# Four more early places for weight blocks, a new order of the steps, and filler products ahead of two late steps

### What does this kernel compute?

```python
def _token_mixer(h, valid, w_in, b_in, ...):
    proj = h @ w_in + b_in
    aq, ak, av, gq, gk, gv, gz, gb, ga, mga, mgb = jnp.split(proj, SPLIT_IDX, axis=-1)
    ya = _sliding_window_sink_attention(aq, ak, av, sinks)
    yb = _gated_deltanet(gq, gk, gv, gz, gb, ga, conv_w, ...)   # causal conv, silu, chunked delta rule, norm, times silu(z)
    merged = jax.nn.sigmoid(mga) * (ya @ w_branch_a) + jax.nn.sigmoid(mgb) * (yb @ w_branch_b)
    return merged @ w_out + b_out

h = _layernorm(h, ln_in_g, ln_in_b)
mix = _token_mixer(h, valid, ...)
h = _layernorm(ALPHA * h + mix, ln1_g, ln1_b)
h = _layernorm(ALPHA * h + (jax.nn.silu(gate) * up) @ w_ffn_out, ln2_g, ln2_b)   # gate, up = split(h @ w_ffn_in)
```

### Which lines change?

Four places of 512 KB are added that are open from the start and close when their memory is first written: over stage (until the first group's sum), zraw and the memory behind it (until the fold of gz), gate_b and gate_a (until the fold of mgb), and sc with the attention buffers behind it (until the values or the first scores). ScalarE and VectorE wait at these points until the last block in the place has been used. The places of the blocks are assigned anew by the same rule. ORDER and INPUT are replaced by other interleavings of the same steps (the two ORDER strings are left out of the diff; the new one holds the same steps of every list). Some work moves between engines: the normalising of tile 0 goes from VectorE to ScalarE, the two halves of the affine of tile 1 swap engines, the last tap of projection 2 goes from ScalarE to VectorE, and the first triangle of logs goes to ScalarE. keep_busy issues 12 products of 128 columns ahead of the gated output's turn and 4 ahead of the second branch product.

```diff
--- before.py
+++ after.py
@@ -53,11 +53,11 @@
 TAIL_OWN = P - OWN
 STATS_BY = "DDDA"
-XHAT_BY = "DDDA"
-TAP_BY = "AAADDAAAAAAAAAAA"
-TRI_BY = "DDDDDDDDDD"
-AFFINE_BY = ("AD", "AD", "AD", "DA")
+XHAT_BY = "ADDA"
+TAP_BY = "AADDDAAAAAAAAAAA"
+TRI_BY = "ADDDDDDDDD"
+AFFINE_BY = ("AD", "DA", "AD", "DA")
 B_BA = 0
@@ -89,7 +89,7 @@
 RAW = 6
 RING = 4
-MORE = {"early_k": 4, "early_v": 4, "h": 8, "kv": 2, "u": 1, "kdec": 1, "xd": 2, "att": 3, "work": 5, "whi": 1}
+MORE = {"h": 8, "kv": 2, "u": 1, "kdec": 1, "xd": 2, "att": 3, "work": 5, "whi": 1}
 C_IDENT, C_INCL, C_GT, C_ONES, C_PAIR, C_HALVES, C_LEVEL = range(7)
 META_LEVELS = META.bit_length() - 1
@@ -131,14 +131,14 @@
 FOLD_LAG = 2
-BUSY_O, BUSY_Y, BUSY_MERGED, BUSY_MIX, BUSY_NORM = 0, 0, 0, 6, 8
-INPUT = "s0 x0 t0z30 s1 a01 a00 x1 s2 t1 a10 a11 h1 h0 x2 s4 t2z1 a20z1 l1 a21z4 m0z2 w0 m1 h2 w1 l2 x4 t4 a40 h4 l4 s3 w2 x3 p00 l0 p01 t3 a31 a30 b0 h3 p10 l3 p11 c00 I w3 c10 C w4 b1"
+BUSY_O, BUSY_Y, BUSY_MERGED, BUSY_MIX, BUSY_NORM = 12, 4, 0, 6, 8
+INPUT = "s0 s1 x0 t0z30 a01 a00 x1 s2 t1 a10 a11 h1 h0 x2 t2z1 s4 a20z1 l1 a21z4 m0z2 h2 w0 m1 l2 w1 x4 t4 a40 h4 l4 s3 l0 w2 x3 p00 p01 w3 t3 a31 a30 b0 h3 p10 p11 c00 C l3 I c10 w4 b1"
 INPUT_KINDS = {"s": "stats", "x": "xhat", "t": "turn", "a": "affine", "h": "hi", "l": "lo", "m": "metamix",
                "b": "bahalf", "p": "kvpart", "c": "kvhalf", "w": "split", "I": "inputs", "C": "consts"}
@@ -272,7 +272,7 @@
...
 def plan():
@@ -344,6 +344,14 @@
 SPLIT_RANK = {b: n for n, b in enumerate(SPLIT)}
+EARLY_PLACES = {"early_k": (NCH - 1, ("silu", 0)), "early_v": (NCH - 1, ("silu", GH)),
+                "early_stage": (1, ("grpend", GROUP_AT["aq", 0])), "early_z": (1, ("fold", GROUP_AT["gz", 0])),
+                "early_gates": (1, ("fold", GROUP_AT["mgb", 0])),
+                "early_att": (1, min(("values",), ("att", 0, 0), key=PLACE.get))}
 def region_slots():
     frees = {("h", 0): ("kvhalf", NKV - 1, 1), ("whi", 0): ("kvhalf", NKV - 1, 1),
@@ -354,8 +362,10 @@
         frees["u", n] = ("delta", "p", n, 1)
         if n < LAST:
             frees["kdec", n] = ("delta", "t", n, 1)
-    regions, at = [("wst", 0, 0, RAW, -1), ("early_k", 0, RAW, NCH - 1, -1),
-                   ("early_v", 0, RAW + NCH - 1, NCH - 1, -1)], RAW + 2 * (NCH - 1)
+    regions, at = [("wst", 0, 0, RAW, -1)], RAW
+    for name, (more, _) in EARLY_PLACES.items():
+        regions.append((name, 0, at, more, -1))
+        at += more
     for (name, n), step in sorted(frees.items(), key=lambda item: PLACE[item[1]]):
         regions.append((name, n, at, MORE[name], PLACE[step]))
         at += MORE[name]
@@ -368,7 +378,8 @@
 def slots_of_blocks():
     free = {start + i: (freed, start + i) for _, _, start, more, freed in REGIONS for i in range(more)}
-    ends = {RAW + i: PLACE["silu", i // (NCH - 1) * GH] for i in range(2 * (NCH - 1))}
+    ends = {start + i: PLACE[EARLY_PLACES[name][1]] for name, _, start, more, _ in REGIONS if name in EARLY_PLACES
+            for i in range(more)}
     slot, before = {}, {}
     for b in WANTED:
         open_ = [s for s in free if s < RAW or b >= B_AKV and DONE_PLACE[b] < ends.get(s, len(STEPS))]
@@ -381,7 +392,7 @@
 SLOT, BEFORE = slots_of_blocks()
 EARLY = {name: max((DONE_RANK[b] for b in WANTED if start <= SLOT[b] < start + more), default=None)
-         for name, _, start, more, _ in REGIONS if name in ("early_k", "early_v")}
+         for name, _, start, more, _ in REGIONS if name in EARLY_PLACES}
 KV_START = {n: start for name, n, start, _, _ in REGIONS if name == "kv"}
 HOME = {s: s for s in range(SLOTS)} | {RAW + i: KV_START[i % (NCH - 1) + 1] + i // (NCH - 1) for i in range(2 * (NCH - 1))}
@@ -633,6 +644,8 @@
         early = {"early_k": slice(0, GH), "early_v": slice(GH, NKV)}
         raws = {"wst": wst, "h": more_h, "xd": more_xd, "att": more_att, "work": more_work}
+        for name, home in (("early_stage", "stage"), ("early_z", "zraw"), ("early_gates", "gate_b"), ("early_att", "sc")):
+            raws[name] = sb(name, [P, 1, D], place[home])
         over_whi = Region(place["whi"], place["hT"])
         rows_sb = over_whi("rows_sb", [P, NROWS - R_BOUT, GW])
         raws["whi"] = over_whi("more_whi", [P, MORE["whi"], D])
@@ -748,6 +761,11 @@
             eng.wait_ge(w_used, DONE_RANK[b] + 1)
+        def wait_early(eng, name):
+            if EARLY[name] is not None:
+                eng.wait_ge(w_used, EARLY[name] + 1)
         def wait_landed(eng, b):
             eng.wait_ge(w_landed[HOME[SLOT[b]]], 16 * LANDINGS[b])
@@ -941,7 +959,7 @@
                     sp.dma_start(srt[:], short.partition_broadcast(P)).then_inc(const_landed, 16)
                     sp.dma_start(cst[:, C_INCL:, :], consts[:, C_INCL:C_EIGHTHS, :]).then_inc(const_landed, 16)
                 name, n, _ = region_of(b)
-                if (name, n) not in open_ and name != "wst" and name not in early:
+                if (name, n) not in open_ and name != "wst" and name not in EARLY_PLACES:
                     if name in ("h", "whi"):
                         if not open_ & {("h", 0), ("whi", 0)}:
                             wait_used(sp, B_KV + NKV - 1)
@@ -1423,9 +1441,8 @@
                 nc.scalar.activation(hs[:], ps[:, bank, :], ACT.Copy).then_inc(taken[bank], 1)
             def silu_of_conv(j):
-                last = {0: EARLY["early_k"], GH: EARLY["early_v"]}.get(j)
-                if last is not None:
-                    act.wait_ge(w_used, last + 1)
+                if j in (0, GH):
+                    wait_early(act, "early_v" if j else "early_k")
                 act.wait_ge(conv_done, j + 1)
                 nc.scalar.activation(kv_meta[:, j, :], cacc[:, j % 2, 0:SQUARE], ACT.Silu)
                 nc.scalar.activation(kv_rest[:, :, j, :], cacc[:, j % 2, META:].rearrange("p (n t) -> p n t", t=P),
@@ -1557,6 +1574,8 @@
                     wait_filled(act, "fold", n - 2)
                 bank = use["acc", n][0]
                 wide = P * turned_tiles(n)
+                if name == "aq":
+                    wait_early(act, "early_stage")
                 nc.scalar.activation(stage[:, n % 2, 0:wide], ps[:, bank, 0:wide], ACT.Copy).then_inc(taken[bank], 1)
             def fold_result(n):
@@ -1576,6 +1595,7 @@
                     nc.scalar.activation(sgate[:, i % 2, 0:nt], gate_and_up(n, nt, 0), ACT.Silu).then_inc(sgate_ready, 1)
             def values():
+                wait_early(act, "early_att")
                 wait_filled(act, "values")
                 bank = use["values",][0]
                 src = ps[:, bank, :].rearrange("p (i t) -> p i t", t=P)
@@ -2034,6 +2054,8 @@
                 wait_filled(dve, *key)
                 if name in ("aq", "gz", "mgb", "mga"):
                     dst = {"aq": aqT, "gz": zraw, "mgb": gate_b, "mga": gate_a}[name]
+                    if name in ("gz", "mgb"):
+                        wait_early(dve, "early_z" if name == "gz" else "early_gates")
                     take(nc.vector.tensor_tensor(dst[:], fold_view(n), bias_of(n), ALU.add), *key)
                 elif name == "wa":
                     dve.wait_ge(gate_tanh, 2)
@@ -2056,6 +2078,8 @@
                     wait_filled(dve, "scores", a)
                     if a:
                         dve.wait_ge(prob_raw, a)
+                    else:
+                        wait_early(dve, "early_att")
                     src = ps[:, use["scores", a][0], 0:2 * WKEYS].rearrange("p (i t) -> p i t", i=2)
                     mask = srt[:, S_MASK:S_MASK + WKEYS].unsqueeze(1).to_broadcast([P, 2, WKEYS])
                     take(nc.vector.tensor_tensor(sc[:], src, mask, ALU.add), "scores", a)
```

(2 more changed lines are left out.)

### What did one profiled run look like?

One profiled execution on the slowest core, in us unless ns is written; L12 is line 12 of the kernel. 1 busy time (PEld: TensorE's weight loads), 2 busy tenths in 40 slices (PEclk: granted clock), 3 DMA queues, 4 the chain that ended last, 5 costly groups with the idle time before them and its releaser, 6 DMA issues.

```text
span 399.4 us, 7259 instructions; the slowest of 8 cores (396.6 to 399.4 us)
## 1 busy us (share of the span) xinstructions
PE 369.5 (93%) x2829; PEld 281.1 (70%) x2829; DVE 207.8 (52%) x454; ACT 165.0 (41%) x425; POOL 25.1 (6%) x34
## 2 busy tenths in 40 slices
PE   6679999999999879997999999999994999999993
PEld 6669998779999879996999566654452573333661
DVE  3875659455877999999345335354047140000003
ACT  1457598769686312234455436644110002101100
POOL 0112000240303000000000000010002000000000
PEclk9658999999999978999599999999996899999997
DMA  6951321611211322319998899998999999999970
GB/s 180 312 181 44 112 103 53 159 53 54 63 69 46 117 79 98 115 60 237 292 322 241 279 315 342 338 323 264 323 332 339 334 314 325 331 343 319 327 261 27
DMA packets 24481, 84.16 MB, mean 211 GB/s; under 512 B 2816, under 2 KB 3712, under 8 KB 24448
## 3 DMA queue, kind: packets, MB, share of 16 engines
q1 hardware_dynamic: 24288, 83.57, 65.3%
q10 hardware_dynamic: 160, 0.13, 0.1%
HBM read 83.42 MB, written 0.26 MB: 210 GB/s over the span
## 4 chain that ended last, share of the span: by engine, by line
PE 69%; DVE 20%; DMA 3%; ACT 3%; issue 2%; SPq 1%; POOL 0%; DVEq 0%; ACTq 0%
PE ps L1051 28%; PE ps L971 12%; PE ps L1231 10%; DVE cacc L1843 4%; DMA wst<-in_wstream 3%; DVE lane_x L2007 3%; PE ps L1016 3%; DVE lane_tmp L2004 2%; PE ps L1210 2%; PE ps L1166 2%; DVE lane_n L1995 2%; PE ps L1064 2%; PE ps L1256 1%; PE ps L1101 1%; PE ps L1253 1%
## 5 line engine op out<-in xcount | busy, mean ns | idle before, releaser
L971 PE MATMUL ps<-hT,whi 128*128 128x264 f32 x512 | 102.1, 297 | 0.9 <-issue 0.9
L971 PEld LDWEIGHTS ps<-hT,whi 128*128 128x128 f32 x512 | 81.5, 194 | 2.3 <-issue 1.9
L971 PE MATMUL ps<-hT,low_wst 128*128 128x264 f32 x256 | 74.0, 289 | 0.0
L971 PEld LDWEIGHTS ps<-hT,low_wst 128*128 128x128 f32 x256 | 49.4, 193 | 0.0
L1843 DVE SCALAR_TENSOR_TENSOR cacc<-cbuf,col,cacc 128x528 f32<-128x528 f32 x48 | 37.6, 785 | 6.8 <-ACT cacc L1452 5.4
L1016 PE MATMUL ps<-tail,wst 128*128 128x68 f32 (+1 forms) x176 | 31.5, 313 | 7.9 <-DMA wst<-in_wstream 4.7
L1016 PEld LDWEIGHTS ps<-tail,wst 128*128 128x128 f32 x176 | 28.3, 225 | 8.9 <-issue 8.5
L1560 ACT ACTIVATE stage<-ps 128x512 f32<-128x512 f32 (+1 forms) x13 | 7.1, 546 | 55.2 <-PE ps L1051 55.2
L1818 DVE TENSOR_TENSOR low_wst<-wst,whi 128x1024 fp32r<-128x1024 f32 x16 | 19.6, 1225 | 13.9 <-ACT whi L1380 13.7
L2050 DVE TENSOR_TENSOR hid<-sgate,ps 128x256 f32<-128x256 f32 (+1 forms) x6 | 2.4, 400 | 42.8 <-ACT sgate L1576 42.8
L1445 ACT ACTIVATE cbuf<-ps,col 128x264 f32<-128x264 f32 x28 | 13.4, 478 | 25.0 <-PE ps L971 24.9
(11 more groups left out here) (337 smaller groups left out, 666.2 us busy)
## 6 DMA issues: line engine op xcount, KB each, us to landing
wst<-in_wstream SPq DMA_DIRECT2D x50, 512.0 KB, 6.2
more_h<-in_wstream SPq DMA_DIRECT2D x32, 512.0 KB, 12.2
more_kv<-in_wstream SPq DMA_DIRECT2D x24, 512.0 KB, 12.3
more_u<-in_wstream SPq DMA_DIRECT2D x11, 512.0 KB, 14.3
more_work<-in_wstream SPq DMA_DIRECT2D x10, 512.0 KB, 15.4
more_kdec<-in_wstream SPq DMA_DIRECT2D x9, 512.0 KB, 11.5
more_att<-in_wstream SPq DMA_DIRECT2D x6, 512.0 KB, 14.4
more_whi<-in_wstream SPq DMA_DIRECT2D x4, 512.0 KB, 14.1
```

The costliest lines, as they stand in the source:

```text
L971: mm = nc.tensor.matmul(dst, w, v[:, k, at:at + n], start=start and m == 0, stop=stop and m == 2)
```

### How fast was the old version?

| | |
|---|---|
| time, median of 3 runs | 402.26 us (401.64 to 404.18) |
| the profiled execution: its own time, its span on the slowest core | 401.23 us, 399.4 us |
| spans of the 8 cores | 396.6 to 399.4 us |
| granted TensorE clock, mean of a core | 0.935 to 0.951 |
| busy in the span: PE, PEld, DVE, ACT, POOL | 369.5, 281.1, 207.8, 165.0, 25.1 us |
| weight stream and all else read from HBM | 83.42 MB, 210 GB/s over the span |
| the chain that ended last, by engine | PE 69%, DVE 20%, DMA 3%, ACT 3%, issue 2% |

### What happened to the run time?

The kernel now needs 0.82% less time.

The changed kernel takes 399.01 us against 402.26 us, a ratio of 0.9918 with a 95% interval of 0.9898 to 0.9937: 3.3 us less. The profiled execution took 397.46 us; its spans are 392.1 to 395.6 us (before 396.6 to 399.4 us) at a granted clock of 0.947 to 0.962. On the chips of the later runs the clock of some cores fell for long stretches in every kernel, the one before too, so medians tell little there, and the text compares the spans of the cores whose mean granted clock was 0.94 or more (52 cores of the seven executions measured here: 395.3 us).

A forecast was written before the change was run, and what follows sets the result against it. VectorE was taken to set the pace before 190 us, and nearly unbroken TensorE work after. From 402.3 us, 3.2 us for the held clock and 1.0 us for order and shares gave 398.1, predicted as 398.0 us, range 393.0 to 403.0.

The forecast's parts named there:

- The pause at the turn was the place: At the gated output's turn, TensorE works 1.77 of 7.5 us from 299 to 306.5; the clearest gain was forecast there.
- Twelve unread products hold the clock and save 3.2 us: Behind the gated output's turn: if the clock holds, 6.4 us of work from 306.6 to 313 take 3.2 us.
- shorter than TensorE had stood idle when the clock fell: At the turn, twelve products of 3.4 us shorten the pause from about 5.7 to 2.3 us, less than that idle time.
- its way to 406 us: Convolutions on VectorE 4 to 5 us later and unread products ending too early; slower by over 1% had chance 0.12.
- The four products ahead of the second branch hide: Ahead of the second branch product, four unread products were to hide behind VectorE's gating, at no cost.
- The four places save nothing by themselves: In the weight stream, new places give no time of their own, as no product waits for weights there.
- They let the stream end up to 6.5 us earlier: At the weight stream's end: four blocks of 0.52 MB at 325 GB/s, 1.6 us each, land up to 6.5 us earlier.
- The new order and the moved shares act before 190 us and give 1 us there: Before 190 us they fill TensorE's pauses and let VectorE finish convolutions earlier: 1 us, with an uncertainty of several.
- the last block land at about 387 us, some 4 us before the last product: At the kernel's end, the weight stream's last block lands about 4 us before the last product, so TensorE waits for no weights.

### Why was the prediction right in its number and wrong in its cause?

The kernel became 0.8% faster, 399.0 us, where 398.0 us was forecast. The main cause is the new order of the steps. Its tail lays real products of the attention branch into TensorE's wait for the gated output. An edit of the tail alone, on the kernel before, took the span of undisturbed cores (those whose mean granted clock was 0.94 or more) from 397.8 to 395.4 us, 2.4 us, with the turn, TensorE's transposition of the gated output, 4.0 us earlier. What the change has beyond that edit and its unread products gave 2.3 us more on another chip (397.9 to 395.6 us). That is the order ahead of the tail with two more steps in the tail, the shares moved between engines and the new places, and nothing was found for the places. The two gains come from different chips and are not meant to add up to the 3.3 us of the result.

**The pause at the turn was the place: right.** TensorE waited 5.8 us for VectorE there. After, it waits 0, and the first late norm starts 6.3 us earlier (319.7 for 326.0 us). Real work fills about half of the pause, which saves time; the twelve unread products fill the other 2.9 us, which saves none by itself: with them left out, TensorE waits 2.84 us again, and the turn starts at 299.9 against 299.6 us (one chip). The prediction counted only the clock of the 6.4 us behind the pause (3.2 us) and left out that the new order moves real work into the pause.

**Twelve unread products hold the clock and save 3.2 us: wrong, the step that failed.** With the products alone on the kernel before, TensorE still waited 3.0 us, the granted clock was 0.53 and 0.50 (the 1.2 GHz level) in the windows from 303 to 309 us, and the kernel was 1.3 us slower (399.1 for 397.8 us). Two things were wrong in the step. The twelve were put at 3.4 us, from 282 ns each, but that is one of the two overlapping records of a product, and the twelve took 2.94 us, so 3.0 us of the pause were left and not 2.3. And the inference from "shorter than TensorE had stood idle when the clock fell" to "the clock holds" was unsound. In the changed kernel, where real work has shortened the pause and the twelve reach to its end, the clock stays at 1.00 from the turn to the norm on all eight cores of its first trace. But the stretch from the turn to the norm takes 21.7 us with the unread products and 21.8 us without them (means of eight cores of one chip), so what they return in clock the four behind the turn cost again, and no gain of theirs was resolved: 395.6 us with them and 394.5 us without on cores at 0.94 or more, 403.8 and 405.1 us on the slowest core. The prediction had named unread products that end too early as one part of its way to 406 us, and with the products alone that part came true; the other part, convolutions later by 4 to 5 us, did not (the last key and value product came 1.1 us earlier). With the tail alone, which leaves 2.8 us of waiting, the clock fell on core 0 and held on core 1, and core 0 reached the norm 1.7 us later. Core 0's two windows at 0.82 and 0.61 make (0.18 + 0.39) x 3 us x 2 = 3.4 us at half clock, of which half, 1.7 us, is lost. The Trainium skill, "TensorE: Matmul & The Clock Gate", section "HAM oscillation — how this bites in real kernels", reckons the cost of the low clock in the same way, as the throttled time times (1 - 1.2/2.4); the trace agrees. For the case that it describes, thin products that wait for transfers, the same section names a restructured loop as the remedy, which does the products together ahead of the wait; here too the reordering is what paid.

**The four products ahead of the second branch hide: wrong.** They stand on the path: 2.07 us at half clock in the run with the products alone, 1.16 us in the changed kernel, each time with the real product starting as they end.

**The four places save nothing by themselves: right. They let the stream end up to 6.5 us earlier: wrong.** The change without its new places had the turn and the norm at the same 298.2 and 319.7 us and undisturbed cores at 393.7 us, so no gain of the places was found; the places alone gave 398.1 for 397.8 us. Their lead was four blocks at 186 us and none at 300 us (106.1 blocks landed, and 106.2 in the run on the same chip that had only the unread products), and the last landing came at 386.3 us with the places alone and at 386.4 us in that other run. A place holds its block until TensorE has read it. With the places alone the share of the stream from 200 to 220 us was 0.71, where the kernel before had 0.89 (means of eight cores). That it stood still for want of a free place is the reading of these shares; the runs did not isolate it.

**The new order and the moved shares act before 190 us and give 1 us there: right in part, but undersized, and most of what the order gives lies behind 190 us.** The last key and value product came 1.1 us earlier and the inverses 0.8 us. From the inverses to the turn, the stretch shrank from 117.6 us before to 114.1 us with the tail alone and to 111.9 us in the changed kernel. So some 2 us more come from the rest of the order or the moved shares. They do not come from the products or the places: the stretch is 112.5 us with the unread products left out as with them (one chip), 112.3 us with the places left out, and 115.2 us in the kernel before with the tail and the products alone. One difference is where the low clock lies. On core 1 the granted clocks of the three windows of 4 us from 188 to 200 us were 0.82, 0.50 and 0.50 before and 0.89, 0.50 and 0.75 after, while from 180 to 184 us it was 1.00 before and 0.61 after. In the changed kernel's trace six cores have that early fall and take 111.6 us from the inverses to the turn; the two that have it only behind the inverses take 113.0 us. Ahead of the inverses VectorE sets the pace, and behind them TensorE does, so the low clock has moved to where it costs less. That accounts for 1.4 us on six of the cores; no run isolated it, and what else shortens the stretch stays open.

**What was not in the sum: the end gives 3.1 us back.** From the norm to the last group product the kernel before takes 64.4 us, the changed one 67.5 us, both at a granted clock of 1.00. The prediction had the last block land at about 387 us, some 4 us before the last product. The slack was half of that. On core 5 of the kernel before the stream still moves 33 GB/s in this window:

```profile
388.00:390.00 2.00, 2.00 (x22) 1.34 (x20) 0.00 (x0) 0.00 (x0) 0.00 (x0) 1.00 0.08 33
```

The last landing came at 388.3 us (mean of the 8 cores) and the last group product started at 390.4 us. In the changed kernel, whose TensorE is 6.3 us earlier at the norm, the last landing came at 386.1 us, and TensorE reaches its last weights before they have landed:

```profile
379.75 1.08 PE L1069 MATMUL ps<-more_work,hid 128*64 128x256 f32 x8 [0.64 <-DMA more_work<-in_wstream]
381.02 1.08 PE L1069 MATMUL ps<-more_work,hid 128*64 128x256 f32 x8 [0.19 <-DMA more_work<-in_wstream]
383.51 1.08 PE L1069 MATMUL ps<-more_work,hid 128*64 128x256 f32 x8 [1.41 <-DMA more_work<-in_wstream]
```

(core 0 of the changed kernel.) Such waits behind the norm are 1.3 to 2.6 us a core, 1.9 us in the mean; the profile puts the other 1.2 us of the loss down to no wait. So the number held by luck. It counted 3.2 us for a clock that the unread products were to hold and 1 us for the order; it omitted the gain of the filled pause and this loss, and they offset each other: -0.8 at the inverses, -5.7 from there to the turn, +0.2 to the norm, +3.1 to the end make -3.2 us, and the spans differ by 3.1 us.

### What carries over to other kernels?

Fill a wait with real work that is ready, by reordering, before filling it with work that nobody reads: the first removes time, the second can only keep the clock. Here it did not keep it where it ended 3.0 us ahead of the end of the wait, and where it reached the end it brought no gain that was resolved. Work that nobody reads behind the wait is on the path (1.16 to 2.07 us). Where the last weights land shortly before their products, part of a gain in the middle is lost again in waits at the end (here 6.3 us became 3.1 us), so the last landing is to be read as closely as the pause. Four more early places gave a lead of four blocks that was gone at 300 us.

### What had not been expected of the hardware

With the same pause of 2.8 us at the same time (301.4 us), two cores of one run got different clocks behind it: 1.00 and 1.00 on core 1, 0.82 and 0.61 on core 0 in the windows from 301 to 307 us. In this run, which had only the tail of the order changed, core 4 waited as long and to the same time as these two, and its granted clock from 300.9 to 321.2 us was 0.92, as on core 0, where core 1 had 1.00. So the length of the pause does not tell here whether the clock falls.
